# TensorE without the products on constants at the norms, in the local attention and in the routing

## The edit

`spin` and all its calls are taken out. TensorE waits on the semaphores in those places; nothing else is moved, and the results are computed by the same instructions.

```diff
-        def spin(bank, n):
-            for _ in range(n):
-                mm(banks[:, bank, :], ident[:], level[:, 0:4, :].rearrange("p i c -> p (i c)"), start=True, stop=True)
...
-        def turn_h(pe, done, fill=0, mod=None):
-            for t in range(TT):
-                if t == 1 and fill:
-                    spin(5, fill)
+        def turn_h(pe, done, mod=None):
+            for t in range(TT):
...
-        NORM_SPINS = (0, 3, 3, 3)
...
                 mixer_pe(pe, l)
-                turn_h(pe, l * 6 + 4, fill=4)
-                spin(0, 1)
+                turn_h(pe, l * 6 + 4)
                 ffn_pe(pe, n + NS, l * 2 + 1, LAST_DOWN[l])
...
             def norm_pe(j):
                 for t in range(TT):
-                    if t == 1:
-                        spin(1, NORM_SPINS[j])
                     pe.wait_ge(norm_done, 2 * (NORMS + 1 + j) + t + 1)
...
             pe.wait_ge(a_masked, 8)
-            spin(7, 7)
             pe.wait_ge(a_masked, AH)
...
             last.then_inc(route_done, 1)
-            spin(5, 3)
             pe.wait_ge(chosen_ready, 1)
...
             mm(banks[:, 6, 0:P], ones[:], prefix[:], start=True, stop=True).then_inc(counted, 1)
-            spin(5, 10)
             pe.wait_ge(plan_ready, 1)
```

## The computation

```python
# first block, for each of two layers
h = layer_norm(ALPHA * h + 0.5 * swiglu(h, ...))     # FFN 1
h = layer_norm(ALPHA * h + hybrid_mixer(h, ...))     # delta rule, convolution, latent attention
h = layer_norm(ALPHA * h + 0.5 * swiglu(h, ...))     # FFN 2
# second block: shift, scale, gate come from c
def modulated_residual(x, c, g, w_mod, b_mod, fn):
    h = rms_norm_2(x, g) * (1 + scale) + shift
    return x + gate * fn(h)
# fn in order: short convolution, FFN, local (dilated) attention with 15 heads,
# mixture of 8 experts (router, the 2 best of 8 for each token); a last rms_norm_2
```

## The kernel as it stood

| quantity | before |
|---|---|
| time, median of three runs | 2815.9 us |
| profiled execution: its own time / its span | 2817.78 us / 2815.9 us |
| TensorE products (PE) busy | 2753.7 us (98%) |
| VectorE (DVE) busy | 2192.7 us (78%) |
| ScalarE (ACT) busy | 1512.1 us (54%) |
| mean granted TensorE clock | 0.990 |
| chain that ended last | PE 87%, DVE 7%, DVEq 2%, ACT 2%, issue 1%, DMA 1% |
| L1024 (the product in `spin`), recorded passes / median of one | 78 / 592 ns |

### One profiled run, no edit

How to read it: one execution, slowest core, us unless ns; L and a number is a source line. 1 busy time by engine, 2 the same in 40 slices (tenths; PEclk the granted TensorE clock), 3 DMA queues, 4 the chain that set the end, 5 groups by cost and what they waited for, 6 DMA issues and landing times.

```text
span 2815.9 us, 41967 instructions
## 1 busy us (share of the span) xinstructions
PE 2753.7 (98%) x15680; PEld 2361.0 (84%) x15680; DVE 2192.7 (78%) x2699; ACT 1512.1 (54%) x1690; POOL 29.7 (1%) x83
## 2 busy tenths in 40 slices
PE   8999999999999999999999999999999999999997
PEld 7889898888888999888896887858888888888886
DVE  7877886888787799788865554649889888988987
ACT  4435534454444463445432543527777776776774
POOL 2000000000000000000000000000000000000000
PEclk9999999999999999999999999999999999999999
DMA  9765422686776443268644553429999999999995
GB/s 310 246 209 175 142 102 90 233 274 231 236 256 235 165 133 121 68 223 278 227 156 154 194 193 128 142 82 355 354 347 345 348 341 350 349 337 355 336 352 200
DMA packets 407394, 659.78 MB, mean 234 GB/s; under 512 B 14410, under 2 KB 251832, under 8 KB 407288
## 3 DMA queue, kind: packets, MB, share of 16 engines
q1 hardware_dynamic: 407288, 658.32, 66.9%
HBM read 657.23 MB, written 1.05 MB: 234 GB/s over the span
## 4 chain that ended last, share of the span: by engine, by line
PE 87%; DVE 7%; DVEq 2%; ACT 2%; issue 1%; DMA 1%; SPq 0%; ACTq 0%
PE banks L810 18%; PE banks L811 18%; PE banks L812 18%; PE banks L828 12%; PE banks L829 6%; PE banks L806 2%; DVE ffn_tmp L2035 1%; PE banks L1435 1%; PE banks L912 1%; PE banks L2495 1%; PE banks L2407 1%; DVE panel_rest L1979 1%; DVE expert_rest L1317 1%; DVEq L2028 1%; PE banks L1559 1%
## 5 line engine op out<-in xcount | busy, mean ns | idle before, releaser
L810 PE MATMUL banks<-ffn_arena 128*128 128x512 f32 (+1 forms) x1988 | 747.9, 376 | 2.0 <-DVE ffn_arena L1327 1.0
L1317 DVE TENSOR_TENSOR expert_rest<-expert_raw,ffn_arena 128x2048 fp32r<-128x2048 f32 (+1 forms) x306 | 647.0, 2161 | 81.1 <-ACT ffn_arena L1142 76.6
L812 PE MATMUL banks<-ffn_arena 128*128 128x512 f32 (+1 forms) x1924 | 709.8, 369 | 0.0
L1142 ACT ACTIVATE ffn_arena<-expert_raw 128x2048 fp32r<-128x2048 f32 (+1 forms) x306 | 539.3, 1815 | 64.0 <-PE banks L812 53.6
L828 PE MATMUL banks<-ffn_arena 128*128 128x512 f32 x1440 | 510.5, 398 | 0.5 <-DVE ffn_arena L1223 0.5
L811 PE MATMUL banks<-expert_rest,ffn_arena 128*128 128x512 f32 (+1 forms) x1216 | 461.6, 380 | 0.0
L810 PEld LDWEIGHTS banks<-ffn_arena 128*128 128x128 f32 x1988 | 374.4, 188 | 70.3 <-issue 2.7
L812 PEld LDWEIGHTS banks<-ffn_arena 128*128 128x128 f32 x1924 | 362.6, 188 | 69.8
L829 PE MATMUL banks<-ffn_arena 128*128 128x256 f32 x1440 | 404.3, 281 | 0.0
L828 PEld LDWEIGHTS banks<-ffn_arena 128*128 128x128 f32 x1440 | 270.6, 188 | 67.6 <-issue 1.1
L810 PE MATMUL banks<-ffn_arena,mix_high 128*128 128x256 f32 x984 | 280.8, 285 | 1.7 <-DVE panel_rest L1979 1.7
(11 more groups left out here) (461 smaller groups left out, 3938.9 us busy)
## 6 DMA issues: line engine op xcount, KB each, us to landing
expert_raw<-in_moe_w_gate_dram SPq DMA_DIRECT2D x90, 1024.0 KB, 5.1
expert_raw<-in_moe_w_up_dram SPq DMA_DIRECT2D x90, 1024.0 KB, 5.3
expert_raw<-in_moe_w_down_dram SPq DMA_DIRECT2D x90, 1024.0 KB, 5.1
gate_w<-in_ffn_w_gate_dram SPq DMA_DIRECT2D x55, 1024.0 KB, 5.2
up_w<-in_ffn_w_up_dram SPq DMA_DIRECT2D x55, 1024.0 KB, 5.2
down_w<-in_ffn_w_down_dram SPq DMA_DIRECT2D x55, 1024.0 KB, 5.1
mod_unit<-in_mod_w_dram SPq DMA_DIRECT2D x48, 1024.0 KB, 5.2
panel<-in_w_in_dram SPq DMA_DIRECT2D x48, 1024.0 KB, 5.3
```

Of the source, the lines that this page charges most:

```text
L810: mm(out, w[0], x[0], start=start, stop=False)
L812: return mm(out, w[1], x[0], start=False, stop=stop)
L1142: act_fn(high[:, half, :], tile[:, half, :], ACT.Copy).then_inc(expert_hi, 1 if h else 1 + skipped)
L1317: tt(rest[:, half, :], tile[:, half, :], high[:, half, :].bitcast(F32), ALU.subtract).then_inc(expert_lo, 1 if h else 1 + skipped)
```

## Measured

Change in run time: +0.79%.

The kernel became slower: 2838.39 us (median of six) against 2815.94 us, 22.4 us more. The ratio is 1.0079, with a 95% interval of 1.0067 to 1.0091. The profiled execution has a span of 2836.5 us, 20.6 us more than that of before.

A forecast was written before the change was run, and what follows sets the result against it. TensorE was taken to carry 87% of the chain, waiting for VectorE at the changed places, with the clock as the cost. Norms +2.4 and +4.5, attention -1.0, router +1.7, gather +0.5 sum to +8; +7 was taken: 2823 us, range 2814 to 2832.

The forecast's parts named there:

- the attention's term: Attention, behind the wait for the masks: transposes start 2.7 us earlier, one half-clock stretch loses 1.7 us; -1.0 us together.
- The norms: Half-clock loss behind lengthened norm waits: two in the first block at 1.2 us each (+2.4), three in the second at 1.5 (+4.5).
- Router and gather: Router and choice: low clock on the narrow products, +1.7 us; gather before the first expert: +0.5 us.
- the 0.5: Gather before the first expert: a loss of only +0.5 us, since the transfers take up part.

## Looking back

### Why the prediction was wrong

The prediction said 2823 us, range 2814 to 2832; measured were 2838.4 us. The direction was right, and so was the kind of cost: behind every place where the constant products were taken out, the granted clock fell to half for a stretch, and the loss reached the end. How long the clock stays low was wrong.

**The step that failed** is the attention's term, "-2.7 + 1.7 = -1.0": a start that is 2.7 us earlier, against a loss of 1.7 us for one stretch of 3.4 us at half clock. With the attention's products left out alone the kernel took 9.4 us more (2827.72 against 2818.32 us). The earlier start was real (2.5 us in both traces). The length of the stretch was not: the clock stayed at 1.2 GHz for 37.6 us in the changed kernel and 34.1 us with this part alone, while TensorE was busy 29.7 of 32 us with 128-column transposes and 64-column products. The step took 3.4 us, a length read where the low clock had ended by itself, as the length of any fall. That stretch lies at 1838 to 1844 us of the kernel before: TensorE ran 16 transposes back to back from 1839.7 us, and the clock was up again near 1842.9 us. Behind the attention's wait stand 15.7 us (at full clock) of transposes in threes between 64-column products; at half clock they took 27.6 us. What ends a low stretch is not settled: in the changed kernel the same 16 transposes, 3.68 us, passed at half clock, and the clock rose only in the 512-column products behind them.

**The main cause of the result** is therefore the clock, which falls at waits of TensorE that are now empty (3.6 us idle at the attention's masks, 8.5 us ahead of the gather), and in the attention stays at half through the narrow work behind the wait. That one place gives 9.4 of the 22.4 us, more than any other. Four 512-column products put behind the same wait, 6.2 us on the path, ended the low stretch: that kernel took only 3.4 us more than before, and its transposes ran at full clock. The seven products put back alone into the changed kernel gave back about 7.8 us.

**The norms** were priced at 2.4 + 4.5 = 6.9 us and cost 9.9 us when left out alone. The mechanism held; the size was off in the first block, where they cost 2.9 and 3.0 us in the changed kernel's trace, and 1.9 and 2.0 us with the norms' products left out alone, instead of 1.2 each. The low stretch at the first of them in the changed kernel, 0.26 x 20 x 2 = 10.4 us, reached into the FFN's products. The norms of the second block gave 0.7 + 1.3 + 1.5 = 3.5 us in the first of these traces and 0.7 + 2.6 + 1.6 = 4.9 us in the second, around the 4.5 us that they were priced at.

**Router and gather** were priced at 1.7 + 0.5 = 2.2 us and cost 2.9 us alone, inside what that measurement can tell. The low clock was long there too, 0.30 x 40 x 2 = 24 us, but TensorE was busy only 23.8 of those 40 us, so it cost little: a low stretch costs what the work in it loses, not its length. The reason given for the 0.5, that the transfers take up part, was not borne out: between the first expert product and the last the lag of the changed kernel behind the kernel before goes from 20.56 to 20.52 us.

With the attention's measured 9.4 us in place of -1.0 the sum would have been 6.9 + 9.4 + 2.2 = 18.5 us, or 2834.4 us.

The Trainium skill, TensorE: Matmul & The Clock Gate, says under "What's actually happening" that "the default state is throttled, and activity releases the throttle". The trace agrees at the attention's wait: TensorE was busy 0.88 of 4 us, and the granted clock went from 1.00 to 0.50. Activity by the profile's busy time did not release it there: 29.7 busy microseconds of 32 left it at half. The same page, under "HAM oscillation", has an example of another kernel with 1.67 us throttled behind each wait; here it was 6.8 to 10.4 us at a norm of the first block and 34 to 38 us in the attention, and the measurement decides.

### What to carry to other kernels

Before a wait of TensorE is left empty, look at what runs behind it. If that is narrow work (transposes, small heads), the low clock can outlast the wait many times over, and the cost goes by that work (15.7 us became 27.6 us), not by the length of a low stretch seen elsewhere. Size the filling to end when the wait does: four products held the clock here as seven did, but a gain in time by the shorter filling was not shown. Where the wait cannot be filled, a few wide products directly behind it can cost less than the narrow work at half clock (3.4 against 9.4 us here).

### What the runs showed of the hardware that was not expected

- The granted clock stayed at half for 34.1 and 37.6 us while the records had TensorE busy over 90% of the time, most of it in transposes and 64-column products; the same work at full clock did not bring it down (1.00 from 1828 to 1846 us with the wide products ahead of it).
- Stretches that the change doesn't touch moved by up to 3.5 us between executions (from the FFN behind the first block's norm in layer 0 to the norm in layer 1 the lag went from 3.41 to -0.12 us). Part of it is that the clock's short falls came at other moments (0.66 at 1047 to 1052 us in the kernel before, 1.00 at the same work in the changed one); the rest was not traced. 23 executions of the kernel before on one chip spread from 2813.75 to 2820.89 us.
